# Sample rows' search moved among the prompt's search rounds, and the attention bias moved from TensorE to GpSimd

**Profile.** One profiled execution on the slowest core, in us unless ns is written; L12 is line 12 of the kernel. 1 busy time (PEld: TensorE's weight loads), 2 busy tenths in 40 slices (PEclk: granted clock), 3 DMA queues, 4 the chain that ended last, 5 costly groups with the idle time before them and its releaser, 6 DMA issues.

```text
span 813.6 us, 20222 instructions
## 1 busy us (share of the span) xinstructions
PE 765.3 (94%) x7577; PEld 704.9 (87%) x7577; DVE 586.5 (72%) x1151; ACT 421.3 (52%) x1259; POOL 391.3 (48%) x576
## 2 busy tenths in 40 slices
PE   3999999999999999999999599989899998999998
PEld 3889888899999999998999599867677878898998
DVE  3745867989988999899999957787956467555121
ACT  6755674353575697547653646455445454422120
POOL 3353735245845594549464536259362427410220
PEclk9999999999999999999999899979999999999999
DMA  8312021210103230221121245594553634341632
GB/s 279 90 36 73 14 86 56 91 55 9 54 2 106 66 106 14 88 84 59 60 79 44 101 118 170 154 260 115 148 179 121 208 118 144 123 137 60 206 106 90
DMA packets 69765, 83.55 MB, mean 103 GB/s; under 512 B 20298, under 2 KB 55802, under 8 KB 69418
## 3 DMA queue, kind: packets, MB, share of 16 engines
q1 hardware_dynamic: 64986, 68.68, 27.0%
q0 software_dynamic: 4688, 13.64, 5.8%
HBM read 64.95 MB, written 17.34 MB: 101 GB/s over the span
## 4 chain that ended last, share of the span: by engine, by line
PE 43%; issue 24%; DVE 23%; ACT 5%; POOL 2%; DVEq 1%; DMA 1%; SPq 0%; ACTq 0%; POOLq 0%
PE psum L1315 11%; PE psum L2263 6%; PE psum L2260 5%; DVE flag L2018 5%; DVE bit_kept L2032 4%; PE psum L1246 3%; PE psum L2188 3%; PE psum L1264 3%; POOL w_low L543 2%; PE psum L1225 2%; PE psum L1231 1%; DVE flag_count L943 1%; PE psum L1229 1%; DVE bits_so_far L2035 1%; DVE candidate L2028 1%
## 5 line engine op out<-in xcount | busy, mean ns | idle before, releaser
L2263 PE MATMUL psum<-w_high,xT_high 128*128 128x256 f32 x640 | 184.3, 288 | 11.4 <-ACT stage L1794 10.0
L2018 DVE TENSOR_SCALAR_CACHE_REDUCE flag<-scores,candidate 128x384 f16<-128x384 f32 (+2 forms) x192 | 181.7, 946 | 6.9
L2263 PE MATMUL psum<-w_low,xT_high 128*128 128x256 f32 x640 | 180.5, 282 | 0.0
L2263 PE MATMUL psum<-w_high,xT_low 128*128 128x256 f32 x640 | 180.4, 282 | 0.0
L543 POOL TENSOR_TENSOR w_low<-w_raw,w_high 128x256 fp32r<-128x256 f32 (+1 forms) x144 | 110.1, 801 | 66.6 <-ACT w_high L1676 56.7
L2263 PEld LDWEIGHTS psum<-w_high,xT_high 128*128 128x128 f32 x640 | 121.5, 190 | 14.3 <-ACT stage L1794 7.0
L2263 PEld LDWEIGHTS psum<-w_high,xT_low 128*128 128x128 f32 x640 | 121.5, 190 | 0.4
L2263 PEld LDWEIGHTS psum<-w_low,xT_high 128*128 128x128 f32 x640 | 121.6, 190 | 0.0
L2260 PE MATMUL psum<-xT_high,w_high 128*128 128x384 f32 (+3 forms) x312 | 102.8, 329 | 1.3 <-POOL w_low L543 1.3
L2260 PE MATMUL psum<-xT_low,w_high 128*128 128x384 f32 (+3 forms) x312 | 99.7, 319 | 0.0
L2260 PE MATMUL psum<-xT_high,w_low 128*128 128x384 f32 (+3 forms) x312 | 99.6, 319 | 0.0
(11 more groups left out here) (329 smaller groups left out, 1832.6 us busy)
## 6 DMA issues: line engine op xcount, KB each, us to landing
w_raw<-in_w_main SPq DMA_DIRECT2D x40, 512.0 KB, 3.9
x_rows<-in_x_prompt SPq DMA_DIRECT2D x8, 512.0 KB, 6.1
page_keys<-in_cache_kt SPq DMA_DIRECT2D x32, 128.0 KB, 4.4
page_keys<-in_cache_kt POOLq DMA_DIRECT2D x32, 128.0 KB, 4.0
page_values<-in_cache_v SPq DMA_DIRECT2D x32, 128.0 KB, 4.1
page_values<-in_cache_v POOLq DMA_DIRECT2D x32, 128.0 KB, 3.7
x_res<-in_x_prompt SPq DMA_DIRECT2D x32, 128.0 KB
out<-y_rows SPq DMA_DIRECT2D x32, 128.0 KB
```

Of the source, the lines that this page charges most:

```text
L2018: dve.tensor_scalar(JK[:, 0:w], sc, threshold(k), None, op, ALU.add, accum_out=CNT[:, k:k + 1]).then_inc(s["dve_chain"], 1)
L2263: last = pe.matmul(ps(BANK[n], w, rows(i)), x[:, k, row0(i):row0(i) + rows(i)], ww[:, sl, k, 0:w], start=first, stop=final)
```

**Old kernel.**

| what | value |
|---|---|
| median of the runs | 810.33 us |
| profiled execution, its own time | 815.33 us |
| its span | 813.6 us |
| TensorE matmul busy | 765.3 us (94%) |
| VectorE busy | 586.5 us (72%) |
| ScalarE busy | 421.3 us (52%) |
| GpSimd busy | 391.3 us (48%) |
| VectorE busy of 400 to 450 us | 48.23 of 50 us |
| VectorE busy of 550 to 600 us | 41.18 of 50 us |
| TensorE waits for ScalarE's `stage` (L1794) between 440 and 535 us | 9.4 us in 2 waits |

**Computes.**

```python
score = jnp.einsum('bths,bth->bts', jax.nn.relu(s), iw)      # s: indexer logits
score = jnp.where(causal[None], score, -jnp.inf)
_, idx = lax.top_k(score, topk)                              # topk = 256
...
logits = jnp.einsum('btngd,btknd->btngk', qg, k_sel) * HEAD_DIM ** -0.5
bias = rel_table[t5_bucket(q_pos[None, :, None] - idx)]
logits = jnp.where(valid, logits + bias, -jnp.inf)
p = jax.nn.softmax(logits, axis=-1)
```

**Change tried.** The sample rows get 16 candidates each on 128 partitions, so that four bits a round need 8 rounds in place of 11. Their rounds stand between groups of three rounds of the prompt's search; the flags' matmul goes into the bank of a later job behind job `n` of `FLAGS_AT`, and ScalarE copies its result out. The sample's mask is made right after the prompt's. A round of the prompt's search has one small operation fewer, and its counts write to two buffers in turn. The bias is no longer split in halves and multiplied: it is spread over 128 partitions in memory and read back, GpSimd adds it to the mask's last 256 columns (`mask_bias`), and VectorE takes the maximum in two passes, far columns and near ones. In short:

```diff
-NCAND = 8
-SHIFTS = [28, 25, 23, 20, 17, 14, 11, 8, 5, 2, 0]
+NCAND = 16
+SHIFTS = [27, 23, 19, 15, 11, 7, 3, 0]
+FLAGS_AT = {29: 0, 39: 1, 46: 2, 51: 3, 58: 4, 66: 5, 72: 6, 77: 7}
...
             def count(threshold, op, done):
                 for k, sc, w in tiles:
-                    dve.tensor_scalar(JK[:, 0:w], sc, threshold(k), None, op, ALU.add,
+                    if k >= 2:
+                        dve.wait_ge(s["dve_chain"], done + k - 1)
+                    dve.tensor_scalar((JK, CU)[k % 2][:, 0:w], sc, threshold(k), None, op, ALU.add,
                                       accum_out=CNT[:, k:k + 1]).then_inc(s["dve_chain"], 1)
-                    dve.wait_ge(s["dve_chain"], done + k + 1)
+                dve.wait_ge(s["dve_chain"], done + 6)
...
-                    dve.scalar_tensor_tensor(CAND[:, 0:6], U[:, 0:6], BITI[:, bass.ds(it, 1)], XM[:, 0:6],
-                                             ALU.bitwise_or, ALU.bitwise_xor).then_inc(s["dve_chain"], 1)
-                    count(lambda k: CAND[:, k:k + 1].bitcast(F32), ALU.is_ge, done + 1)
+                    count(lambda k: CAND[:, k:k + 1].bitcast(F32), ALU.is_ge, done)
                     dve.tensor_scalar(HIT[:, 0:6], CNT[:, 0:6], float(TOPK), BITF[:, bass.ds(it, 1)],
-                                      ALU.is_ge, ALU.mult).then_inc(s["dve_chain"], 1)
-                    dve.tensor_tensor(U[:, 0:6], U[:, 0:6], HIT[:, 0:6], ALU.bitwise_or).then_inc(s["dve_chain"], 1)
+                                      ALU.is_lt, ALU.mult).then_inc(s["dve_chain"], 1)
+                    dve.scalar_tensor_tensor(CAND[:, 0:6], HIT[:, 0:6], BITI[:, bass.ds(it, 1)], CAND[:, 0:6],
+                                             ALU.bitwise_xor, ALU.bitwise_xor).then_inc(s["dve_chain"], 1)
...
+            sample_sign(dve, link)
+            sample_try(dve, link, 0)
+            rounds(2, 5)
             scan(0)
+            for r in range(SROUNDS):
+                sample_keep(dve, link, r)
+                if r + 1 < SROUNDS:
+                    sample_try(dve, link, r + 1)
+                first = 5 + 3 * r
...
+                    rounds(first, first + 3)
...
             masks()
+            sample_mask(dve, link)
             scan(3)
...
+            def sample_flags(n, r):
+                pe.wait_ge(s["job_copied"], PREV[n + 3] + 1)
+                pe.wait_ge(s["sample_flags_ready"], r + 1)
+                pe.matmul(flags_at(n), SAME[:, :], FLG[:, :], start=True, stop=True).then_inc(s["sample_flags_summed"], 1)
...
+                    if n in FLAGS_AT:
+                        act.wait_ge(s["sample_flags_summed"], FLAGS_AT[n] + 1)
+                        act.activation(FSUM[:, :], flags_at(n), ACT.Copy).then_inc(s["sample_flags_copied"], 1)
...
-                    if k0 < k1:
-                        for half in (BH, BL):
-                            pe.matmul(ps(bank, k1 - k0, o=k0), ANR[:, :],
-                                      half[:, h, k0 - (t - 1) * P:k1 - (t - 1) * P], start=False, stop=False)
...
+            def mask_bias(end):
+                while made[0] < end:
+                    ge(gp, s["max_ready"], m - AH + 1)
+                    gp.tensor_tensor(MB[:, h, NEAR - near:NEAR], mask, BIAS[:, h, NEAR - near:NEAR], ALU.add)\
+                        .then_inc(s["mask_bias_ready"], 1)
...
-                    dve.tensor_tensor_reduce(lg, lg, mask, -HD ** -0.5, 3e38, ALU.add, ALU.min, accum_out=NB[:, h:h + 1])\
-                        .then_inc(s["max_ready"], 1)
+                    if far:
+                        link(dve.tensor_tensor_reduce(lg, lg, MSK[:, SC0[t]:SC0[t] + far], -HD ** -0.5, 3e38, ALU.add, ALU.min,
+                                                      accum_out=FARM[:, m % 2:m % 2 + 1]))
+                    dve.wait_ge(s["mask_bias_ready"], m + 1)
+                    dve.tensor_tensor_reduce(lg, lg, MB[:, h, NEAR - near:NEAR], -HD ** -0.5, first, ALU.add, ALU.min,
+                                             accum_out=NB[:, h:h + 1]).then_inc(s["max_ready"], 1)
...
-                dve.wait_ge(s["bias_high_ready"], 1)
-                dve.tensor_tensor(BL[:, :, :], BRAW[:, :, :], f(BH[:, :, :]), ALU.subtract).then_inc(s["bias_low_ready"], 1)
```

More of the change, by code:

```diff
@@ L35 @@
 NEAR = 2 * P
-CONSTS_IN = 14 * 16
+CONSTS_IN = 13 * 16
 UL = 383
@@ L39 @@
 BR = SB * AH
-NCAND = 8
-SHIFTS = [28, 25, 23, 20, 17, 14, 11, 8, 5, 2, 0]
-AGAIN = {1: 0, 9: 1}
+NCAND = 16
+SHIFTS = [27, 23, 19, 15, 11, 7, 3, 0]
+AGAIN = 6
 SROUNDS = len(SHIFTS)
@@ L239, in hymba_step @@
         BITF = sb("bit_value", [ROUNDS])
-        BITI = sb("bit", [ROUNDS], I32)
+        BITI = sb("next_bit", [ROUNDS + 1], I32)
         CNT = sb("count", [7])
@@ L258, in hymba_step @@
         IWC = sb("index_weight_col", [1])
-        WSEL = sb("index_weight_sel", [NCAND * SB])
         CBI = sb("candidate_bits", [SROUNDS + 1], I32)
-        SAME = sb("same_row", [BR], BF16)
-        KEEP = sb("bits_to_keep", [2], I32)
+        SAME = sb("same_row", [P], BF16)
+        KEEP = sb("bits_to_keep", [1], I32)
         FLG = sb("enough", [1], BF16)
+        FSUM = sb("enough_sum", [1])
         HMT = sb("head_mask_tmp", [SB])
         NB = sb("neg_max", [8])
+        FARM = sb("neg_max_far", [2])
         RS = sb("row_sum", [2, 8])
@@ L270, in hymba_step @@
         XMIX, _ = over(SQK0, ("mix_sample_T", [KC, SB], F32))
+        WSEL, _ = over(SQK0 + 448, ("index_weight_sel", [NCAND * SB], F32))
         MN = sb("ho_sample_stats", [3])
@@ L347, in hymba_step @@
               for x, o in enumerate((W0 - 8192, W0 - 4096, W0, W0 + 4096, S0 + SCW * 2, S0 + SCW * 2 + 4096))]
-        QPD, JKS, CUS, _ = over(I0, ("q_padded", [2, SB, 32], F32), ("flag_sample", [PAST + 8], F16),
-                                ("flag_count_sample", [PAST + 8], F16))
+        QPD, _ = over(I0, ("q_padded", [2, SB, 32], F32))
         assert _e <= cur[0]
-        TRF, ANT, _ = over(cur[0], ("causal_add_f", [P], F32), ("antidiagonal", [P], F32))
+        TRF, _ = over(cur[0], ("causal_add_f", [P], F32))
         VN, PN, DG, _e = over(cur[0] - 2048, ("v_new", [UW], F32), ("prob_new", [BR], F32), ("diag", [BR], F32))
@@ L371, in hymba_step @@
         RSM, _e = over(H0, ("relu_sample", [PAST + 1], F32))
-        BRAW, = over(R0_, ("bias_raw", [AH, NEAR], F32))[:1]
-        BL, = over(R0_, ("bias_low", [AH, NEAR], F32R))[:1]
-        VT, BH, PT0, PT1, _e = over(H0, ("values_T", [NT, UW], F32), ("bias_high", [AH, NEAR], F32R),
+        BIAS, = over(R0_, ("bias", [AH, NEAR], F32))[:1]
+        VT, MB, PT0, PT1, _e = over(H0, ("values_T", [NT, UW], F32), ("mask_bias", [AH, NEAR], F32),
                                     ("pT_0", [NT, P], F32), ("pT_1", [NT, P], F32))
@@ L393, in hymba_step @@
         d_hv = nc.dram_tensor("hv_spill", [2, SB, NG, HD], F32)
-        d_ut = nc.dram_tensor("bias_spill", [AH, UL], F32)
+        d_ut = nc.dram_tensor("bias_spill", [P, AH, UL], F32)
         d_ao = nc.dram_tensor("attn_sample_spill", [SB, 512], F32).ap()
@@ L448, in hymba_step @@
                 SIDE[KEYS_AT[n]].append(("logits", n // 4))
[L449 to L452, removed]
         for c, m in enumerate(MASK_AT):
@@ L733, in sp_tail @@
                 if y == SOUTS[0]:
-                    sp.wait_ge(s["scores_ready"], NA)
+                    sp.wait_ge(s["max_ready"], NA)
                     sp.wait_ge(s["attn_values_done"], NA // 2)
@@ L770, in sample_state @@
                 link(last)
+                mask_bias(11)
                 for b in range(SB):
@@ L775, in sample_state @@
                 last.then_inc(s["sample_state_ready"], 1)
+                mask_bias(14)
                 gp.wait_ge(s["sample_state_ready"], 1)
@@ L784, in sample_state @@
                     gp.wait_ge(s["sample_hq_padded"], hh + 1)
+            made = [0]
+            def mask_bias(end):
+                while made[0] < end:
+                    m = made[0]
+                    t, h = tile(m), m % AH
+                    near = min(t + 1, 2) * P
+                    ge(gp, s["max_ready"], m - AH + 1)
+                    mask = MSK[:, SC0[t] + (t - 1) * P:SC0[t] + (t + 1) * P] if t >= 2 else TRI[:, 2 * P - near:2 * P]
+                    gp.tensor_tensor(MB[:, h, NEAR - near:NEAR], mask, BIAS[:, h, NEAR - near:NEAR], ALU.add)\
+                        .then_inc(s["mask_bias_ready"], 1)
+                    made[0] += 1
             def gain(x):
@@ L805, in gp_tail @@
             gp.memset(QPD[:, :, :, :], 0.0).then_inc(s["sample_q_cleared"], 1)
+            gp.wait_ge(s["bias_in"], 16)
+            gp.wait_ge(s["masks_ready"], 6)
+            gp.wait_ge(s["intra_products_ready"], NT * NG)
+            mask_bias(AH)
             load_key_pages(gp, numbers, 3)
@@ L817, in gp_tail @@
                     .then_inc(s["sample_state_out"], 16)
-            for n in (11, 13, 15):
-                load_key_pages(gp, numbers, n)
+            mask_bias(16)
+            load_key_pages(gp, numbers, 11)
```

(138 more changed lines are left out.)

33 lines of the change are left out of this document (3 added, 30 removed).

**After the run.** The kernel now needs 2.1% more time.

The changed kernel takes 828.13 us, the median of ten runs (821.58 to 832.34), beside 810.02 us of the kernel before: a ratio of 1.0211 with a 95% interval of 1.0166 to 1.0256, or about 17 us more. The kernel before spreads from run to run too (803.4 to 819.6 us over all the comparisons here), and its profiled execution of 815.33 us is one of its longer ones; the changed kernel's is 827.16 us, so the two traces stand only 12 us apart. Ratios leave out slow executions, those over 1.5% above the fastest of the same kernel, so a ratio can differ from that of the two medians beside it.

The account below looks back on a forecast made before the run. The prediction took VectorE's search to set the end, with TensorE idle behind it. From 810 us it added 10 for the search, took off 9, 9 and 4 in the tail and added 3 for the second pass: 801 us, 787 to 815.

Parts of the forecast that it names:

- a search that ends 10 us later: VectorE's search: 29 us of added work against 19 us saved, so its end comes about 10 us later.
- a tail that is 22 us shorter: Tail gains: 9 us in the first sixteen heads, 9 us from bias matmuls, 4 us from the bias split.
- the second pass: VectorE's maximum in the tail: 0.3 to 0.4 us more a head, mostly hidden, 3 us back.
- the other side: Unchained counts save nothing, VectorE waits at the sample's meetings, half the tail's gain: 821 us; slower by over 1%, chance 0.2.
- The terms that were added: VectorE's search gains eight sample rounds, 18 us, the sign pass, 1.5 us, and the sample's mask, 9 us: 29 us.
- the saving in the rounds: Prompt's search on VectorE: 31 kept-bits updates gone, some 11 us, and unchained counts, 8 us; together 19 us.
- the sample's mask: Seven passes added to VectorE's work in the search, estimated at 9 us.
- the sign pass: A pass added to VectorE's work in the search, 1.5 us.
- the search sets the end: Waits run through VectorE to the last mask at 441.5 us; every microsecond VectorE finishes later is paid in full.
- The first sixteen heads lose 9 us: Tail: VectorE limits these heads at 4 us each; without sample rounds TensorE sets about 3.5 us, 9 us less.
- The bias matmuls are worth 9 us in the remaining heads: Tail: bias matmuls leave TensorE; at an issue rate of 0.12 us, those of the remaining heads save some 9 us.
- The split of the bias, 4 us: The bias split, on the chain before the last key and query tiles, goes: 4 us saved.

Follow-up runs that it names:

- the sample part alone: The changed kernel with the whole bias part put back as before (12 KB write, halves, matmuls, one pass for the maximum): 809.65 us, ratio 1.0002.
- the short write: The changed kernel with the bias table written once (12 KB, not 1532 KB) and read back in reversed row order: 813.0 us, ratio 1.0038.

**Why the prediction was wrong.**

The forecast was 801 us, from a search that ends 10 us later and a tail that is 22 us shorter, less 3 us for the second pass; 821 us was its price for the other side, from other causes than the one that came.

**The main cause was a term that the sum didn't have.** The failed step is that the write of the bias table was put at nothing, without a reason. The table is 12 KB; the change writes it 128 times, 1532 KB in one transfer issued at 63 us, in the midst of the 32 gathers of index keys that GpSimd issues one behind the other. Two gathers, which take 2.5 us by themselves, then landed after 17.20 and 13.59 us. In the trace's records each of the two is 16 pieces of 4 KB: eight had begun within 2.3 us of the issue, and the other eight began only 15.3 to 16.6 us behind it in the first gather and 11.9 to 13.0 us in the second. GpSimd waits for each, and it also makes the low weights and the causal term of the scores, so TensorE stood still for 9.2 us and the search of the top 256 started at 153.75 us in place of 137.32. The delay stayed. Before, the end hung on that search; in the changed kernel two paths meet there, VectorE's masks and ScalarE's decay of the last recurrence group, which follows TensorE's jobs, and both came 15.2 us later than with the table written once (458.91 against 443.76 us, 460.70 against 445.55). The transfer alone, put into the kernel before, brought it to 830.44 us (ratio 1.0251); the changed kernel without it took 813.0 us (1.0038), and with it issued at 200 us, behind the gathers, 815.6 us (1.0045). The description of the change calls this line "spread over 128 partitions in memory"; the prediction's sum has terms for the search and the tail alone. The line was in the full diff with its three dimensions.

Two rules of the Trainium skill, in "DMA: Bandwidth & Descriptors", fit what the trace shows. The section "Why a DMA increments its semaphore by 16 and not by 1" says that a transfer is split over the largest number of engines, up to 16, that divides the slowest dimension on both sides. Here that dimension is 8, and the DMA share of 0.40 to 0.43 of 16 engines during the write agrees with eight engines at work, and so do the trace's records of single pieces, with at most nine of the write's rows under way at a time and half of each late gather let through. The section "Queues, rings and completion order" says that an engine changes between queues only at whole packets, of at most 64 descriptors (it calls 9 to 17 typical). With 1024 rows on eight engines two packets of 64 rows each would do, an estimate by that page, and two gathers that each wait for one. The trace agrees: the held half of the first gather began when 552 of the write's 1024 rows had, that of the second when 999 had; no record shows where such a packet ends.

**"The search ends 10 us later": wrong, its length didn't change.** The terms that were added held; the saving in the rounds was sized too small. A quiet round went from 7.14 to 6.42 us, by the same place of two rounds in the chains of before and of after:

```profile
392.42 1.02 issue
...
399.56 1.01 issue
```

```profile
247.25 0.89 issue
...
256.18 0.89 issue
...
262.89 0.89 issue
...
269.31 0.89 issue
```

That is 0.72 us a round and 22 us in 31 rounds. By the timelines of VectorE, from the start of each instruction of the rounds to the start of the next, all 31 took 251.6 us before, 222.1 us in the changed kernel and 218.6 us with the sample part alone: 29.5 and 33.0 us less, where 19 us were forecast. A prompt round with a sample round beside it takes 8.93 us (247.25 to 256.18) in place of 6.42, so 2.5 us each and 20 us in eight, beside 18 us forecast; the sample's mask took 9.0 us, as estimated, and the sign pass 1.5. So 31 us came in and 29.5 went out, and the search lasted 305.2 us against 306.0; with the sample part alone 304.4.

Of what the rounds lost beyond the quiet 22 us, a part is a wait that was already there: the operation that takes the counts into a bit (`bit_kept`) has a median of 232 ns, but three of its 31 cases took 7.8 us before, for GpSimd (last section). All cases over the median cost 24.4 us before (31.6 - 31 x 0.232), 20.6 us after and 14.1 us with the sample part alone; the rounds fell otherwise against GpSimd's work. The prediction's other premise, that the search sets the end, held before, where ScalarE's decay of the last group was ready at 433.83 us, 9.5 us ahead of the last mask. In the changed kernel VectorE waits 1.8 us for it, with the long write or without, so a last mask that came earlier by itself would have gained nothing there. The chain of waits behind that decay runs over GpSimd's recurrence state between 425 and 446 us; what holds it up wasn't tried.

**"The first sixteen heads lose 9 us": right in kind, smaller in size.** The prediction took VectorE for the limit there. With the sample's rounds out of them, and the bias as before, they took 52.8 us in place of 59.3: 6.5 us. With the bias on GpSimd too, only 2.3 to 3.3 us were left: its sums stand in GpSimd's order ahead of loads of the sample's key pages, and TensorE waited 3.3 us for one of those, which fits the difference but was not tried by itself.

**"The bias matmuls are worth 9 us in the remaining heads": wrong.** They left, and with the new bias and the short write heads 16 to 39 took 79.9 us in place of 79.7, and those after them 57.4 in place of 59.9: 2.4 us gained. In heads 16 to 39 TensorE's busy time fell from 74.1 to 68.8 us and its idle time rose from 5.7 to 11.1. Its transposes wait for ScalarE's copy of the transposed probabilities of the head before: 10.0 us of it in the tail, 5.0 us before. The step that failed is to take TensorE as the limit of these heads; a head's round over TensorE, VectorE and ScalarE, which the second pass lengthens, was about as long. That it is the second pass that makes up for the matmuls was not run by itself.

**The split of the bias, 4 us: too much.** From TensorE's resumption behind the search to the first exponential the kernel took 75.3 us before and 70.7 us after, which looks like the forecast. But with the sample part alone, where the split still stands, it took 72.8 us, for the sample's sign pass left that stretch as well; that leaves 1 to 2 us for the split.

**What to carry to other kernels.**

Price every transfer of a change where it will run, not only where its data is used: count its bytes, and ask what else is under way on the same engines, above all small transfers that somebody waits for one at a time. A large transfer that nobody waits for can be put where no such chain runs; the same 1532 KB cost 15 to 17 us beside the gathers and left the kernel within half a per cent of the one before when it came 140 us later. And time taken from an engine is a gain only as far as the next wait around the loop allows: look at what would release that engine next before counting it.

**What the runs showed of the hardware.**

A transfer of 1532 KB that keeps the mean DMA share near 0.4 held up gathers of 2.5 us for 17.20 and 13.59 us, though half of the engines' time was free by that share. Half of each gather's 16 pieces began within 2.3 us of its issue, the other half 12 to 17 us behind it.

A VectorE operation on six elements a partition can wait for a whole run of GpSimd's. The timeline of VectorE before shows one of 7.81 us, and GpSimd's timeline of before 14 instructions without a gap (start us, us):

```profile
211.95 7.81 DVE L2032 TENSOR_SCALAR bit_kept<-count,bit_value 128x6 int32<-128x6 f32 x1
```

```profile
210.00 2.80 POOL L1539 TENSOR_TENSOR q_decayed<-q_decayed,hq 128x256 f32<-128x256 f32 x4
212.77 5.57 POOL L543 TENSOR_TENSOR w_low<-w_raw,w_high 128x256 fp32r<-128x256 f32 x8
218.31 1.42 POOL L1549 TENSOR_TENSOR intra<-intra,intra_mask 128x256 f32<-128x256 f32 x2
220.08 0.37 POOL L1554 TENSOR_SCALAR hgrn_state<-hgrn_state,chunk_decay 128x128 f32<-128x128 f32 x1 [0.35 <-PE psum L2170]
```

The wait ends at 219.76 us, when GpSimd's run ends at 219.73 and its next instruction hasn't begun. The counts before it, which write an accumulator, ran at their usual speed beside the same work of GpSimd. The Trainium skill says in "SBUF — State Buffer", section "Who interferes with whom", that such an operation without an accumulator may take a pair of ports that VectorE and GpSimd share, and that the one blocks while the other holds it for an instruction. The trace agrees, with the addition that the wait here lasted over a run of instructions and not over one.
